# Beta and gate columns of the third layer: weights made the stationary operand, result transposed by TensorE

## Chip, cores and metric

The kernel runs on one core of a Trainium2 chip. The metric is the device time of one execution in microseconds (us); 2723.39 us before the change, the median of three runs.

## What is computed

Four transformer layers over 512 tokens of width 1024. Layers 1 and 2 are attention blocks; then 16 meta tokens are put ahead, so that layers 3 and 4 work on 528 tokens. Layer 3 is a gated delta rule with short convolutions, layer 4 a windowed attention. Each layer ends in a feed-forward part. The change touches only the two small vectors per token that layer 3's delta rule needs:

```
sizes = [D_CONV, D_CONV, D_CONV, 3 * DN_DIM, DN_DIM, DN_HEADS, DN_HEADS]
a_gate_in, a_gate_out, a_h, qkv, z, beta_raw, alpha_raw = jnp.split(h @ w_in, splits, -1)
...
beta = jax.nn.sigmoid(beta_raw)
g = -jnp.exp(a_log) * jax.nn.softplus(alpha_raw + dt_bias)
o = gated_delta_rule(padw(q), padw(k), padw(v), padw(beta), padw(g))[:, pad:]
```

With four heads, `beta_raw` and `alpha_raw` are together 8 columns of the input projection (528 tokens, contraction over 1024 features), each to be scaled by its token's reciprocal root mean square, `rstd`.

## The kernel before

Activations lie with features on partitions and tokens along the free dimension: a tensor is 8 tiles of 128 features by 528 tokens. Weights are streamed in slabs of 128 output features. SyncE loads a slab into `raw` (ring of two), ScalarE rounds it to `w_hi` (`split_hi`, L751), GpSimd makes the remainder `w_lo` (`split_lo`, L540), and TensorE multiplies (`slab`, L1130): for each of 8 feature tiles, three products (hi by hi, hi by lo, lo by hi), each in two matmuls of 264 tokens, so 48 matmuls a slab. A slab of even number accumulates in PSUM banks 0 and 1, an odd one in banks 2 and 3; VectorE reads the result out and signals `acc_free[0]` or `acc_free[1]`, on which the next slab of that parity waits. Banks 4 to 7 serve the rest.

Stage `even` is layer 3's input projection, 28 slabs in pairs q0 to q0+13. The program of each engine is written out by hand, and the engines meet only in semaphores:

- TensorE, `even` at L1323: `first_pair` (pair q0, the sums of squares between its slabs, and `turn_root`, L1164: five small plain-f32 matmuls that turn `rstd` into columns, tokens on partitions), then pairs q0+1 to q0+7 (`many`), then the 8 columns for beta and gate (L1333), a wait for VectorE (`ba_dve` 4), and then eight slabs (pairs q0+8 to q0+11), each followed by a sum of squares over `sq` (L1342), and two more pairs.
- The columns for beta and gate are computed with the activations stationary: for each of five token chunks (16 tokens and four of 128), each of 8 feature tiles and each of the three products, a 128-column piece of `h_hi` or `h_lo` is loaded as weights and 8 columns of `w_ba_hi` or `w_ba_lo` are streamed. That is 120 matmuls, into bank 4, tokens on partitions.
- VectorE, `even` at L1803: makes `rstd`, runs the convolutions on the first 12 slabs in PSUM (`conv_tile`, with `root_cols` copying the `rstd` columns once in the first tile), reads out the four `zed` slabs and rescales `x` behind them, clears `ba`, waits for the columns, scales them by `rstd_col` into `ba`, and makes two small tensors for the softplus (ending in `ba_dve` 4). Then come the convolution slabs (`prod`, `padded`, three taps, `conv_y`) with `l2_tile` between them. The first convolution slab writes its taps into banks 4 and 5.
- ScalarE, `even` at L945: SiLU of the convolved tiles, the table for exponential and logarithm, a wait for `ba_dve` 4, four small activations on the columns, and then for each of eight tiles the square `sq` (L976), the rounding of the next slab, a logarithm and an exponential.

In the rows below `ps<-w_ba_hi,h_hi` names first the streamed and then the stationary operand; `128*128 128x8` is the stationary operand's shape and then the streamed one's. `ba_done`, `ba_dve` and `ba_act` are the semaphores between the three engines on this path.

Of the kernel before, what the change touches and what calls it, by code (L numbers as in the profile page):

```python
# [17 lines left out]
P = 128  # L18
D = 1024
DT = D // P  # L20
META = 16
# [12 lines left out]
BANK = 512  # L34
# [6 lines left out]
DN_H = 4  # L41
# [150 lines left out]
def build(nc, d):  # L192
# [6 lines left out]
    with ctx:  # L199
# [71 lines left out]
        qkv = big("qkv", [P, 12, TOK], f32, wide_at[0])  # L271
        zed = big("zed", [P, DN_H, TOK])
        conv_y = big("conv_y", [P, 4, TOK])
        bias_sb = small("bias_sb", [P, 2, 2, (RPB_R - 1) * GRID], f32, 0)

        s_sb = small("s_sb", [P, 2, 2, 514])
# [41 lines left out]
        def bank(k):  # L318
            return ps[:, k * BANK:(k + 1) * BANK]
# [422 lines left out]
        def _(act):  # L742
# [202 lines left out]
            def even(st):  # L945
# [18 lines left out]
                        nc.scalar.activation(zed[:, 2 * i + s, :], zed[:, 2 * i + s, :], ACT.Silu)  # L964

                act.preload_act_table_set(ROOT_SET)
                act.wait_ge(ba_dve, 4)
                nc.scalar.activation(dn_s[:, 1, :, :], ba[:, :, 0:DN_H], ACT.Exp, scale=-1.0).then_inc(ba_act, 1)
                nc.scalar.activation(dn_s[:, 3, :, :], dn_s[:, 2, :, :], ACT.Exp).then_inc(ba_act, 1)
                nc.scalar.activation(ea[:, :], a_log, ACT.Exp).then_inc(ba_act, 1)  # L970
                act.wait_ge(ba_act, 2)
                nc.scalar.activation(dn_s[:, 3, :, :], dn_s[:, 3, :, :], ACT.Ln, bias=1.0).then_inc(ba_act, 1)

                for j in range(8):
                    s = j % 2
                    nc.scalar.activation(sq[:, s, :], qkv[:, j, :], ACT.Square).then_inc(tn_sq, 1)  # L976
                    split_hi(q0 + 9 + j // 2, s)
                    act.wait_ge(tn_ms, st.tn0 + j + 1)
                    if j >= 2:
                        act.wait_ge(tn_out, st.tn0 + j - 1)  # L980
                    nc.scalar.activation(halves_of(root[:, s, :], 2), acc(3, 2), ACT.Ln, bias=eps_col)\
                        .then_inc(tn_rt, 1)
                    act.wait_ge(tn_rt, st.tn0 + j + 1)
                    nc.scalar.activation(root[:, s, :], root[:, s, :], ACT.Exp, scale=-0.5).then_inc(tn_r, 1)
                for i in (13, 14):
                    for s in range(RING):
                        split_hi(q0 + i, s)
# [121 lines left out]
        def _(pe):  # L1109
# [213 lines left out]
            def even(st):  # L1323
                hi, lo = h_hi[st.h], h_lo[st.h]
                q0 = st.slab0 // 2
                first_pair(st, 2, hi, lo)
                many(q0 + 1, 7, 2, hi, lo)
                pe.wait_ge(ba_dve, 2)
                for c in range(5):
                    n, t0 = (META, 0) if c == 0 else (P, META + P * (c - 1))  # L1330
                    for k in range(DT):
                        for w, a in ((w_ba_hi, hi), (w_ba_hi, lo), (w_ba_lo, hi)):
                            last = nc.tensor.matmul(bank(4)[0:n, 8 * c:8 * c + 8], a[:, k, t0:t0 + n], w[:, k, :],  # L1333
                                                    start=(k == 0 and w is w_ba_hi and a is hi),
                                                    stop=(k == DT - 1 and w is w_ba_lo))
                last.then_inc(ba_done, 1)
                pe.wait_ge(ba_dve, 4)
                for j in range(8):
                    slab(q0 + 8 + j // 2, j % 2, 2, hi, lo)
                    pe.wait_ge(tn_sq, st.tn0 + j + 1)  # L1340
                    for po, to, m in chunks(2):
                        last = nc.tensor.matmul(ps[:, 6 * BANK + po:6 * BANK + po + m], ones, sq[:, j % 2, to:to + m],  # L1342
                                                start=True, stop=True)
                    last.then_inc(tn_ms, 1)
                many(q0 + 12, 2, 2, hi, lo)
# [140 lines left out]
        def _(dve):  # L1486
# [316 lines left out]
            def even(st):  # L1803
# [15 lines left out]
                def conv_tile(i):  # L1819
                    for s in range(RING):  # L1820
                        ended(i + q0, s)
                        scaled(halves_of(padded[:, s, 3:3 + TOK], 2), acc(s, 2), st.pre).then_inc(acc_free[s], 1)
                        if isinstance(i, int) and s == 0:
                            root_cols(st)
                        if not isinstance(i, int):
                            wait(ev_silu, 2 * i + s - 1)
                        taps(acc(2 + s, 2), padded[:, s, :], [dn_taps[:, 2 * i + s, k:k + 1] for k in range(4)], ev_in,
# [3 lines left out]
                for j in range(4):  # L1831
# [5 lines left out]

                fill(ba[:, :, :], 0.0).then_inc(ba_dve, 1)
                wait(ba_done, 1)
                tt(ba[0:META, 0, :], bank(4)[0:META, 0:8], rstd_col[0:META, 4:5].to_broadcast([META, 8]), ALU.mult)  # L1840
                tt(ba[:, 1:5, :], bank(4)[:, 8:40].rearrange("p (c n) -> p c n", n=8),
                   rstd_col[:, 0:4].unsqueeze(2).to_broadcast([P, 4, 8]), ALU.mult)
                tt(dn_s[:, 0, :, :], ba[:, :, DN_H:8], dt_bias.unsqueeze(1).to_broadcast([P, 5, DN_H]), ALU.add)
                stt(dn_s[:, 2, :, :], dn_s[:, 0, :, :], -1.0, dn_s[:, 0, :, :], ALU.mult, ALU.min).then_inc(ba_dve, 1)

                def l2_tile(j):
                    wait(tn_r, st.tn0 + j + 1)
# [3 lines left out]
                for j in range(4):  # L1851
                    i = q0 + 8 + j
                    ended(i, 0)
                    tt(halves_of(prod[:, :], 2), acc(0, 2), halves_of(rstd_sq[:, :], 2), ALU.mult)\
                        .then_inc(acc_free[0], 1)
                    l2_tile(2 * j)
                    ended(i, 1)
                    tt(halves_of(padded[:, 0, 3:3 + TOK], 2), halves_of(prod[:, :], 2), acc(1, 2), ALU.mult)\
# [236 lines left out]
```

## Time and profile before

| | |
|---|---|
| three timed runs, median (lowest to highest) | 2723.39 us (2719.45 to 2733.85) |
| the profiled execution's own time | 2697.41 us |
| its span, first to last instruction | 2695.6 us |
| TensorE matmul busy in the span | 2595.6 us, 96% |
| TensorE weight load busy | 2249.1 us, 83% |
| VectorE, ScalarE, GpSimd busy | 935.9 us, 966.7 us, 1220.9 us |
| mean granted TensorE clock | 0.973 of full speed |

Times inside the span are counted from its first instruction. A row of a timeline gives start, duration, engine, line, what is written from what, shapes and the number of instructions merged in it; matmuls overlap, so the distance from start to start says more than the duration. An engine's idle time before a row stands in brackets with what ended it. A clock of 1.00 is 2.4 GHz, 0.50 is 1.2 GHz. In the page's table of 40 slices the granted clock is 9 tenths or more but for some slices in the last half.

### The profile page before, as it was taken

The page shows a single profiled execution, that of the slowest core. Times are in us where ns is not written, and L with a number is a line of the kernel's source. Part 1 is how long each engine was busy: PE and PEld are TensorE (multiplying, and loading weights), DVE is VectorE, ACT ScalarE, POOL GpSimd, SP SyncE. Part 2 cuts the span into 40 slices and gives each one's busy share as a digit, 9 for nine tenths or more (in the row PEclk, how much of TensorE's full clock was granted, in tenths as well). Part 3 has the DMA queues.
Part 4 walks back from the last instruction along what each step waited for, and adds up shares of the span by engine and source line. Part 5 has one row for each costly group of instructions (what it writes and reads, how often), then busy time and mean ns, then how long its engine had stood idle before and what let it go on. Part 6 is the DMA issues. An engine that isn't in the chain of part 4 may idle for free.

```text
span 2695.6 us, 46856 instructions
## 1 busy us (share of the span) xinstructions
PE 2595.6 (96%) x16338; PEld 2249.1 (83%) x16338; DVE 935.9 (35%) x1714; ACT 966.7 (36%) x2241; POOL 1220.9 (45%) x1032
## 2 busy tenths in 40 slices
PE   7999999999998999999998887999999989999999
PEld 7767888888866888888998787999999957998897
DVE  3263221222153321226743343440442265442341
ACT  4284222332286322234323223321233467332231
POOL 4554444444573444444433453444444354444443
PEclk9999999999999999999988898999999979999999
DMA  4221232222250222222211001222222200222222
GB/s 166 78 52 67 93 106 84 93 102 84 88 85 17 94 94 100 92 100 97 84 57 56 1 17 47 86 96 84 93 98 82 71 17 17 86 93 101 86 99 96
DMA packets 80488, 212.92 MB, mean 79 GB/s; under 512 B 30336, under 2 KB 33024, under 8 KB 80384
## 3 DMA queue, kind: packets, MB, share of 16 engines
q1 hardware_dynamic: 80384, 211.56, 23.3%
q8 instruction: 62, 1.02, 0.1%
q14 instruction: 42, 0.34, 0.0%
HBM read 209.44 MB, written 2.10 MB: 78 GB/s over the span
## 4 chain that ended last, share of the span: by engine, by line
PE 90%; DVE 3%; ACT 2%; issue 2%; POOL 1%; DMA 0%; DVEq 0%; ACTq 0%; POOLq 0%; SPq 0%
PE ps L1130 78%; PE ps L1363 3%; PE ps L1279 2%; PE ps L1262 2%; PE ps L1249 1%; DVE s_sb L1540 1%; PE ps L1145 1%; ACT s_sb L850 1%; PE ps L1333 1%; POOL bias_sb L618 1%; PE ps L1283 1%; DVE s_sb L1515 0%; ACT p_t L862 0%; DMA mem_in<-mem_d 0%; PE ps L1198 0%
## 5 line engine op out<-in xcount | busy, mean ns | idle before, releaser
L540 POOL TENSOR_TENSOR w_lo<-raw,w_hi 128x512 fp32r<-128x512 f32 (+1 forms) x704 | 976.4, 1408 | 1201.3 <-ACT w_hi L751 1201.3
L751 ACT ACTIVATE w_hi<-raw 128x512 fp32r<-128x512 f32 (+1 forms) x704 | 426.4, 653 | 1365.8 <-PE ps L1130 1346.6
L1130 PE MATMUL ps<-h_hi,w_hi 128*128 128x264 f32 (+2 forms) x3216 | 900.9, 329 | 15.3 <-POOL h_lo L683 8.0
L1130 PE MATMUL ps<-h_lo,w_hi 128*128 128x264 f32 (+2 forms) x3216 | 898.7, 329 | 0.0
L1130 PE MATMUL ps<-h_hi,w_lo 128*128 128x264 f32 (+2 forms) x3216 | 896.3, 328 | 0.0
L1130 PEld LDWEIGHTS ps<-h_hi,w_hi 128*128 128x128 f32 x3216 | 546.3, 189 | 76.5 <-issue 17.0
L1130 PEld LDWEIGHTS ps<-h_lo,w_hi 128*128 128x128 f32 x3216 | 541.8, 189 | 54.9 <-issue 1.0
L1130 PEld LDWEIGHTS ps<-h_hi,w_lo 128*128 128x128 f32 x3216 | 542.5, 189 | 53.8
L1130 PE MATMUL ps<-act_lo,w_hi 128*128 128x512 f32 (+1 forms) x880 | 280.5, 351 | 0.0
L1130 PE MATMUL ps<-act_hi,w_lo 128*128 128x512 f32 (+1 forms) x880 | 279.8, 350 | 0.0
L1130 PE MATMUL ps<-act_hi,w_hi 128*128 128x512 f32 (+1 forms) x880 | 278.8, 349 | 0.0
L1515 DVE TENSOR_TENSOR x<-x,ps 128x512 f32<-128x512 f32 (+3 forms) x96 | 66.6, 693 | 441.5 <-PE ps L1130 441.5
L1130 PEld LDWEIGHTS ps<-act_hi,w_hi 128*128 128x128 f32 x880 | 153.3, 188 | 24.4
L1130 PEld LDWEIGHTS ps<-act_lo,w_hi 128*128 128x128 f32 x880 | 153.6, 188 | 24.0
L1130 PEld LDWEIGHTS ps<-act_hi,w_lo 128*128 128x128 f32 x880 | 153.9, 188 | 22.7
L1515 DVE TENSOR_TENSOR ps<-gated,ps 128x512 f32<-128x512 f32 (+1 forms) x88 | 61.6, 700 | 167.6 <-PE ps L1130 167.3
L1510 DVE SCALAR_TENSOR_TENSOR ps<-padded,vec,ps 128x528 f32<-128x528 f32 (+1 forms) x132 | 101.2, 767 | 25.2 <-issue 15.5
L634 POOL TENSOR_TENSOR h_lo<-y_sb,h_hi 128x128 fp32r<-128x128 f32 (+3 forms) x104 | 45.5, 438 | 135.4 <-ACT h_hi L886 134.9
L1262 PE MATMUL ps<-cst,s_sb 128*128 128x128 f32 (+1 forms) x568 | 97.2, 301 | 7.1 <-ACT s_sb L850 6.6
L850 ACT ACTIVATE s_sb<-s_sb,n_max 128x512 f32<-128x512 f32 (+5 forms) x176 | 97.4, 553 | 16.0 <-DVE n_max L1540 16.0
L1515 DVE TENSOR_TENSOR act_lo<-ps,act_hi 128x512 f32 (+1 forms) x88 | 61.2, 696 | 104.4 <-ACT act_hi L930 104.4
L1279 PE MATMUL ps<-p_t,v_st 128*64 128x128 f32 (+1 forms) x1136 | 96.1, 299 | 0.0
(222 smaller groups left out, 2350.7 us busy)
## 6 DMA issues: line engine op xcount, KB each, us to landing
raw<-slabs_d SPq DMA_DIRECT2D x288, 512.0 KB, 3.2
raw<-slabs_d SPq DMA_DIRECT2D x64, 704.0 KB, 4.0
rpb_raw<-rpb_d SPq DMA_DIRECT2D x24, 224.0 KB, 5.0
bias_sb<-alibi_d SPq DMA_DIRECT2D x6, 384.0 KB, 4.1
x<-x_d SPq DMA_DIRECT2D x1, 2048.0 KB, 12.6
out_d<-x SPq DMA_DIRECT2D x8, 256.0 KB, 4.5
mem_in<-mem_d SPq DMA_DIRECT2D x1, 1024.0 KB, 9.0
dn_cst<-dn_consts_d SPq DMA_DIRECT2D x1, 512.0 KB, 4.9
```

The costliest lines, as they stand in the source:

```text
L540: nc.gpsimd.tensor_tensor(w_lo[:, s, a * P:b * P], raw[:, s, a * P:b * P], w_hi[:, s, a * P:b * P].bitcast(f32), ALU.subtract).then_inc(lo ...
L618: nc.gpsimd.tensor_tensor(bias_sb[:, i % 2, h, :].rearrange("p (r c) -> p r c", c=GRID), rpb_raw[:, h, :, ::-1], grid_mask.unsqueeze(1).to ...
L634: nc.gpsimd.tensor_tensor(h_lo[st.h][:, st.y + i, q], y_sb[st.h][:, (i * nb + b) % 2, 0:c["nq"]], h_hi[st.h][:, st.y + i, q].bitcast(f32), ...
L751: nc.scalar.activation(w_hi[:, s, a * P:b * P], raw[:, s, a * P:b * P], ACT.Copy)\
L850: nc.scalar.activation(s_h, src, ACT.Exp, bias=n_max[0:p.nq, p.slot, h:h + 1], scale=sign, accum_out=p_sum[0:p.nq, p.slot, h:h + 1]).then_ ...
L1130: last = nc.tensor.matmul(ps[:, s * 2 * BANK + po:s * 2 * BANK + po + n], w[:, s, wk], a[:, k, to:to + n], start=(k == 0 and w is w_hi and ...
L1145: last = nc.tensor.matmul(out, a[:, k, t0:t0 + n], w[:, s, wk], start=(k == 0 and w is w_hi and a is hi), stop=(k == DT - 1 and w is w_lo))
L1262: last = nc.tensor.transpose(bank(4 + h)[0:n, j * P:j * P + p.nq], s_sb[0:p.nq, p.slot, h, 1 + col:1 + col + n], ident[0:p.nq, 0:p.nq])
L1279: nc.tensor.matmul(out[HD * h:HD * h + HD, 0:p.nq], v_st[0:n, p.tile_slot, vb, HD * h:HD * h + HD], p_t[0:n, p.slot, h, j, 0:p.nq], start= ...
L1363: last = nc.tensor.matmul(out[:, h, :], lhs(h), rhs(h), start=True, stop=True)
L1510: return nc.vector.scalar_tensor_tensor(*a, **kw)
L1515: return nc.vector.tensor_tensor(*a, **kw)
```

## The change

TensorE now holds the 8 weight columns stationary and streams 264 tokens per matmul, as a slab does: 48 matmuls, features (8 of them) on partitions, into banks 4 and 5. VectorE scales that by `rstd` into `ba_rows`, which is 8 partitions of `conv_y[3]`, not used yet at that point. TensorE goes on with the next slab without a wait, and behind it transposes `ba_rows` into bank 4 in five pieces. VectorE copies these to `ba` (`tokens_of_ba`) after it has read out that slab, and ScalarE's four activations (`gates`) move behind the first tile's exponential. `turn_root` and `root_cols` of this stage go away, since the scaling now takes place along the free dimension.

```diff
@@ buffers @@
+        ba_rows = conv_y[0:8, 3, :]
@@ ScalarE, even @@
                 act.preload_act_table_set(ROOT_SET)
-                act.wait_ge(ba_dve, 4)
-                nc.scalar.activation(dn_s[:, 1, :, :], ba[:, :, 0:DN_H], ACT.Exp, scale=-1.0).then_inc(ba_act, 1)
-                nc.scalar.activation(dn_s[:, 3, :, :], dn_s[:, 2, :, :], ACT.Exp).then_inc(ba_act, 1)
-                nc.scalar.activation(ea[:, :], a_log, ACT.Exp).then_inc(ba_act, 1)
-                act.wait_ge(ba_act, 2)
-                nc.scalar.activation(dn_s[:, 3, :, :], dn_s[:, 3, :, :], ACT.Ln, bias=1.0).then_inc(ba_act, 1)
+
+                def gates():
+                    act.wait_ge(ba_dve, 5)
...
                     nc.scalar.activation(root[:, s, :], root[:, s, :], ACT.Exp, scale=-0.5).then_inc(tn_r, 1)
+                    if j == 0:
+                        gates()
@@ TensorE, even @@
-                first_pair(st, 2, hi, lo)
+                first_pair(st, 2, hi, lo, cols=False)
                 many(q0 + 1, 7, 2, hi, lo)
                 pe.wait_ge(ba_dve, 2)
-                for c in range(5):
-                    n, t0 = (META, 0) if c == 0 else (P, META + P * (c - 1))
-                    for k in range(DT):
-                        for w, a in ((w_ba_hi, hi), (w_ba_hi, lo), (w_ba_lo, hi)):
-                            last = nc.tensor.matmul(bank(4)[0:n, 8 * c:8 * c + 8], a[:, k, t0:t0 + n], w[:, k, :],
-                                                    start=(k == 0 and w is w_ba_hi and a is hi),
+                for k in range(DT):
+                    for w, a in ((w_ba_hi, hi), (w_ba_hi, lo), (w_ba_lo, hi)):
+                        for po, to, n in chunks(2):
+                            last = nc.tensor.matmul(ps[0:8, 4 * BANK + po:4 * BANK + po + n], w[:, k, :],
+                                                    a[:, k, to:to + n], start=(k == 0 and w is w_ba_hi and a is hi),
                                                     stop=(k == DT - 1 and w is w_ba_lo))
                 last.then_inc(ba_done, 1)
-                pe.wait_ge(ba_dve, 4)
                 for j in range(8):
                     slab(q0 + 8 + j // 2, j % 2, 2, hi, lo)
+                    if j == 0:
+                        pe.wait_ge(ba_dve, 4)
+                        for c in range(5):
+                            n, t0 = (META, 0) if c == 0 else (P, META + P * (c - 1))
+                            last = nc.tensor.transpose(bank(4)[0:n, 8 * c:8 * c + 8], ba_rows[:, t0:t0 + n],
+                                                       ident[0:8, 0:8])
+                        last.then_inc(ba_done, 1)
@@ VectorE, even @@
                         scaled(halves_of(padded[:, s, 3:3 + TOK], 2), acc(s, 2), st.pre).then_inc(acc_free[s], 1)
-                        if isinstance(i, int) and s == 0:
-                            root_cols(st)
...
                 wait(ba_done, 1)
-                tt(ba[0:META, 0, :], bank(4)[0:META, 0:8], rstd_col[0:META, 4:5].to_broadcast([META, 8]), ALU.mult)
-                tt(ba[:, 1:5, :], bank(4)[:, 8:40].rearrange("p (c n) -> p c n", n=8),
-                   rstd_col[:, 0:4].unsqueeze(2).to_broadcast([P, 4, 8]), ALU.mult)
-                tt(dn_s[:, 0, :, :], ba[:, :, DN_H:8], dt_bias.unsqueeze(1).to_broadcast([P, 5, DN_H]), ALU.add)
-                stt(dn_s[:, 2, :, :], dn_s[:, 0, :, :], -1.0, dn_s[:, 0, :, :], ALU.mult, ALU.min).then_inc(ba_dve, 1)
+                tt(halves_of(ba_rows, 2), acc(2, 2)[0:8], halves_of(rstd[0:8, :], 2), ALU.mult).then_inc(ba_dve, 1)
+
+                def tokens_of_ba():
+                    wait(ba_done, 2)
+                    copy(ba[0:META, 0, :], bank(4)[0:META, 0:8])
+                    copy(ba[:, 1:5, :], bank(4)[:, 8:40].rearrange("p (c n) -> p c n", n=8))
+                    tt(dn_s[:, 0, :, :], ba[:, :, DN_H:8], dt_bias.unsqueeze(1).to_broadcast([P, 5, DN_H]), ALU.add)
+                    stt(dn_s[:, 2, :, :], dn_s[:, 0, :, :], -1.0, dn_s[:, 0, :, :], ALU.mult, ALU.min)\
+                        .then_inc(ba_dve, 1)
...
                     tt(halves_of(prod[:, :], 2), acc(0, 2), halves_of(rstd_sq[:, :], 2), ALU.mult)\
                         .then_inc(acc_free[0], 1)
+                    if j == 0:
+                        tokens_of_ba()
                     l2_tile(2 * j)
```

On TensorE, at the end of the old column matmuls, the order before was the following (streamed tile first, then stationary; shape is that of the output).

```order
L1333 MATMUL ps<-w_ba_hi,h_hi_49 128x8
L1333 MATMUL ps<-w_ba_hi,h_lo_50 128x8
L1333 MATMUL ps<-w_ba_lo,h_hi_49 128x8
L1130 MATMUL ps<-h_hi_49,w_hi 128x264 [waits acc_free0,lo_done,ba_dve]
L1130 MATMUL ps<-h_hi_49,w_hi 128x264
```

In the changed kernel, at the same place on TensorE and then behind the slab that follows:

```order
L1337 MATMUL ps<-h_hi_49,w_ba_hi 8x264 x2
L1337 MATMUL ps<-h_lo_50,w_ba_hi 8x264 x2
L1337 MATMUL ps<-h_hi_49,w_ba_lo 8x264 x2
L1135 MATMUL ps<-h_hi_49,w_hi 128x264 [waits acc_free0,lo_done]
...
L1135 MATMUL ps<-h_hi_49,w_lo 128x264 x2
L1347 MATMUL ps<-cst,conv_y 16x8 [waits ba_dve]
L1347 MATMUL ps<-cst,conv_y 128x8 x4
L1352 MATMUL ps<-sq,cst 128x264 [waits tn_sq]
```

The slab no longer waits for `ba_dve`; the transposes do.

On ScalarE, behind the table load, the order before:

```order
L966 ACT_TABLE_LOAD
L968 ACTIVATE dn_s<-ba 128x20 [waits ba_dve]
L969 ACTIVATE dn_s<-dn_s 128x20
L970 ACTIVATE ea<-rows 128x4
L972 ACTIVATE dn_s<-dn_s 128x20 [waits ba_act]
L976 ACTIVATE sq<-qkv 128x528
```

and in the changed kernel:

```order
L967 ACT_TABLE_LOAD
L979 ACTIVATE sq<-qkv 128x528
L752 ACTIVATE w_hi<-raw 128x512 [waits pe_done,raw_full0]
L752 ACTIVATE w_hi<-raw 128x512
L984 ACTIVATE root<-ps,vec 128x528 [waits tn_ms]
L987 ACTIVATE root<-root 128x528 [waits tn_rt]
L971 ACTIVATE dn_s<-ba 128x20 [waits ba_dve]
```

The first square now waits for nothing of the columns; the second one stands behind the four small activations.

## Rows read from the trace of the kernel before

**Rows 1.** The page: shares of busy time, and the chain that ended last.
```profile
PE 2595.6 (96%) x16338; PEld 2249.1 (83%) x16338; DVE 935.9 (35%) x1714; ACT 966.7 (36%) x2241; POOL 1220.9 (45%) x1032
...
PE 90%; DVE 3%; ACT 2%; issue 2%; POOL 1%; DMA 0%; DVEq 0%; ACTq 0%; POOLq 0%; SPq 0%
```

**Rows 2.** The chain in order of time, 1260 to 1500 us: start, duration, what.
```profile
1281.91 0.93 PE ps L1164 x10
1282.96 82.45 PE ps L1130 x672
1365.42 18.35 PE ps L1333 x120
1384.78 8.17 PE ps L1130 x48
```

**Rows 3.** Timeline of TensorE around the columns: start, duration, engine, line, operation.
```profile
1365.01 0.40 PE L1130 MATMUL ps<-h_hi,w_lo 128*128 128x264 f32 x2
1365.26 0.17 PE L1333 MATMUL ps<-w_ba_hi,h_hi 128*16 128x8 f32 x1
...
1365.88 0.25 PE L1333 MATMUL ps<-w_ba_hi,h_hi 128*128 128x8 f32 x1
...
1368.90 0.35 PE L1333 MATMUL ps<-w_ba_hi,h_hi 128*128 128x8 f32 x1
...
1384.78 0.81 PE L1130 MATMUL ps<-h_hi,w_hi 128*128 128x264 f32 x2 [1.03 <-DVE dn_s L1510]
...
1392.80 1.05 PE L1342 MATMUL ps<-sq,cst 128*128 128x264 f32 x4
1393.49 0.60 PE L1130 MATMUL ps<-h_hi,w_hi 128*128 128x264 f32 x2
```

**Rows 4.** Windows: stretch, busy of PE, PEld, DVE, ACT, POOL, granted clock, DMA share, GB/s.
```profile
1365.00:1368.90 3.90, 3.90 (x56) 3.87 (x54) 3.28 (x3) 3.38 (x5) 2.68 (x2) 1.00 0.30 117
1368.90:1389.00 20.10, 19.07 (x90) 18.98 (x90) 1.62 (x6) 1.23 (x6) 0.28 (x1) 0.50 0.07 27
```

**Rows 5.** Timeline of TensorE and VectorE around the turning of rstd, 1281 to 1283.
```profile
1281.32 0.71 DVE L1515 TENSOR_TENSOR rstd_sq<-rstd 128x528 f32<-128x528 f32 x1
1281.51 0.40 PE L1130 MATMUL ps<-h_hi,w_lo 128*128 128x264 f32 x2
1281.75 1.09 PE L1164 MATMUL ps<-cst,rstd 128*128 128x8 f32 x10
1282.11 0.71 DVE L1515 TENSOR_TENSOR padded<-ps,rstd 128x528 f32<-128x528 f32 x1
1282.96 0.48 PE L1130 MATMUL ps<-h_hi,w_hi 128*128 128x264 f32 x2
```

**Rows 6.** Timeline of GpSimd and VectorE, 1360 to 1393.
```profile
1360.35 2.99 POOL L540 TENSOR_TENSOR w_lo<-raw,w_hi 128x512 fp32r<-128x512 f32 x2 [2.88 <-ACT w_hi L751]
1366.22 2.96 POOL L540 TENSOR_TENSOR w_lo<-raw,w_hi 128x512 fp32r<-128x512 f32 x2 [2.88 <-ACT w_hi L751]
1384.55 0.18 DVE L1510 SCALAR_TENSOR_TENSOR dn_s<-dn_s 128x20 f32<-128x20 f32 x1
1392.99 0.71 DVE L1515 TENSOR_TENSOR prod<-ps,rstd_sq 128x528 f32<-128x528 f32 x1 [8.27 <-PE ps L1130]
```

**Rows 7.** Timeline of ScalarE, 1367 to 1396.
```profile
1367.73 1.28 ACT L966 ACT_TABLE_LOAD   x1
1385.12 0.22 ACT L972 ACTIVATE dn_s<-dn_s 128x20 f32<-128x20 f32 x1
1395.38 0.63 ACT L976 ACTIVATE sq<-qkv 128x528 f32<-128x528 f32 x1
```

**Rows 8.** Timeline of TensorE in layer 2's attention, eight transposes of 128 by 128.
```profile
751.95 1.09 PE L1262 MATMUL ps<-cst,s_sb 128*128 128x128 f32 x8
```

**Rows 9.** Windows of line L1283 alone (one a pair), layer 4's attention.
```profile
2170.00:2200.00 30.00, 3.45 (x8) 1.40 (x8) 0.53 0.00 1
2200.00:2270.00 70.00, 9.57 (x31) 4.25 (x31) 1.00 0.01 2
```

More of the change, by code:

```diff
@@ L966, in even @@
                 act.preload_act_table_set(ROOT_SET)
-                act.wait_ge(ba_dve, 4)
-                nc.scalar.activation(dn_s[:, 1, :, :], ba[:, :, 0:DN_H], ACT.Exp, scale=-1.0).then_inc(ba_act, 1)
-                nc.scalar.activation(dn_s[:, 3, :, :], dn_s[:, 2, :, :], ACT.Exp).then_inc(ba_act, 1)
-                nc.scalar.activation(ea[:, :], a_log, ACT.Exp).then_inc(ba_act, 1)
-                act.wait_ge(ba_act, 2)
-                nc.scalar.activation(dn_s[:, 3, :, :], dn_s[:, 3, :, :], ACT.Ln, bias=1.0).then_inc(ba_act, 1)
+                def gates():
+                    act.wait_ge(ba_dve, 5)
+                    nc.scalar.activation(dn_s[:, 1, :, :], ba[:, :, 0:DN_H], ACT.Exp, scale=-1.0).then_inc(ba_act, 1)
+                    nc.scalar.activation(dn_s[:, 3, :, :], dn_s[:, 2, :, :], ACT.Exp).then_inc(ba_act, 1)
+                    nc.scalar.activation(ea[:, :], a_log, ACT.Exp).then_inc(ba_act, 1)
+                    act.wait_ge(ba_act, 2)
+                    nc.scalar.activation(dn_s[:, 3, :, :], dn_s[:, 3, :, :], ACT.Ln, bias=1.0).then_inc(ba_act, 1)
                 for j in range(8):
```

## The prediction

> **What bounds the kernel now.** I read the page first: TensorE's matmuls are busy for 96% of the span, and the chain that ended last lies on TensorE for 90% of it [rows 1]. So time is won only where TensorE does less, idles less or runs at a higher clock. Next the chain in order of time: in layer 3's input projection it never leaves TensorE from 1281.91 to beyond 1392 us, first the turning of rstd (L1164), then 14 slabs in 82.45 us, which is 5.89 us a slab, then 18.35 us for the 120 column matmuls, then one slab that takes 8.17 us instead of 5.89 [rows 2]. The timeline shows why: the 16-token piece takes 1365.26 to 1365.88 us for 24 matmuls, 0.026 us each, the first 128-token pieces 0.11 us each, and from 1368.90 us on everything is slower [rows 3]. The windows give the reason: the granted clock is 1.00 up to there, the 2.4 GHz level, and 0.50, the 1.2 GHz level, until 1389, while the engine still counts as busy [rows 4]. It had been streaming 8 columns a matmul for 3.6 us when the clock fell, and had been running a full slab for over 4 us when it rose. At the end TensorE idles 1.03 us for VectorE's four small operations.
>
> From the first column matmul (1365.26) to the sum of squares behind the next slab (1392.80) 27.54 us pass [rows 3]. That is the stretch to re-cost.
>
> **The change, part by part.**
>
> *Removed from the path:* all 27.54 us.
>
> *Put in its place, new column matmuls:* 48, of the very shape of a slab's except that the stationary operand has 8 columns, not 128. A slab's 48 take 5.89 us [rows 2]. Above, the bound is that they run like the plain f32 matmuls of L1342, a pair in 0.69 us (1392.80 to 1393.49 [rows 3]): 24 pairs, 16.6 us. Below, that the narrow load saves all that a tiny matmul costs, 0.026 us of the slab's 0.123 us each: 4.6 us. I take 5.89, since operand types, streamed width and banks in turn are the slab's and only the load is narrower.
>
> The Trainium skill (TensorE: Matmul & The Clock Gate, section Back-to-back issue gap) gives N/2.4 + 2.5 ns for a matmul at the upper clock, so 112.5 ns for 264 columns, an estimate of 5.4 us for the 48; the slab's rows show 123 ns, with 128-column loads between. By the page the sum below would save 0.5 us more.
>
> *The slab behind it:* 5.89 us at full clock, where it took 8.02 (1384.78 to 1392.80). It no longer waits for VectorE. Its weights are there: GpSimd ends that slab's remainder at 1363.34 us and the next one's at 1369.18 [rows 6], TensorE needs them at 1371.2 and, behind slab, transposes and sum of squares, at 1378.4. The weight loads on SyncE's queue keep number and order; they had nearly stood still from 1369 to 1389 us, with a DMA share of 0.07 [rows 4], and now keep the rhythm of every other slab, in which the chain shows no wait for them.
>
> *Five transposes behind that slab:* eight larger ones take 1.09 us [rows 8], 0.136 each, so 0.7 us for five; I take 0.65, because the first piece has 16 tokens. Below: 0.026 each as in the 16-token piece, 0.1 us. Above: the ten records of L1164 with what follows them, 1.21 us (1281.75 to 1282.96 [rows 5]).
>
> For transposes the same page (section Part 4: PE-mode transpose) gives about 275 ns each inside a kernel, an estimate of 1.4 us for five; the eight in the trace started within half of that per piece. By the page the saving would be 0.7 us smaller.
>
> *Removed, turning of rstd (L1164):* the chain charges it 0.93 us, but I cost it at nothing. The slab behind it reuses banks 0 and 1 and waits for `acc_free[0]`, which VectorE gives with `padded`, from 1282.11 to 1282.82 us; TensorE's slab starts at 1282.96 [rows 5]. Without the turning TensorE will idle there instead. The gain is between 0 and 0.1 us; if VectorE were earlier, it would be the whole 1.2 us. The two copies of `root_cols` that leave VectorE come after `padded` and so don't help.
>
> *VectorE:* one operation on 8 partitions by 528 is added. I cost it as one over 128 by 528, 0.71 us, between the column matmuls' end (1371.2) and the slab's end (1377.0), where VectorE has nothing else. The new wait of TensorE, for this result before the transposes, is thus met 5 us early; without that cover it would cost 0.7 us. Behind `prod` come two copies and two small operations, about 1 us; queued behind them is `l2_tile`, which waits for ScalarE's root anyway.
>
> *ScalarE:* the first square no longer waits for the columns and can go as soon as the table is loaded (1369.01 us [rows 7]). The four small activations move between the first exponential and the second square. That square ran from 1395.38 to 1396.01 [rows 7], and the slab after which TensorE needs it ended near 1399.4 (1393.49 + 5.89); 0.6 us of activations plus 0.65 us for the transposes leave over 2 us. GpSimd and the other stages keep their order.
>
> *Sum:* 27.54 - (5.89 + 5.89 + 0.65) = **15.1 us saved**. All of it lies on the chain, so all later work moves up. Against the profiled execution's own 2697.41 us that gives 2682.3. The median of the timed runs stands 26 us above that execution, by something that both kernels have; taken off the median, 2723.39 - 15.1 = **2708.3 us**. A measurement of this kernel can tell about 0.5% from no change, 13.6 us, so the forecast lies just 1.5 us past that line.
>
> **Rivals.**
>
> *A, the clock falls all the same.* If what counts is how much of the array works, 8 columns of 128 are little. For it: the fall in the old columns, whose busy share was full while next to nothing was computed [rows 4]. Against it: there the stream was 8 wide, here it is 264 wide without a break, and the slab's own stream keeps 1.00. Price: a fall 3.6 us in, as before, doubles the last 2.25 us, and the next slab loses the 2.1 us that it lost before (8.02 against 5.89): 15.1 - 4.4 = 10.7 saved, 2712.7 us.
>
> The Trainium skill (TensorE: Matmul & The Clock Gate, Part 1) describes the gate as set by how busy the engine has lately been, and does not name the number of columns in use. By that the stream of 264 keeps the clock, and A falls.
>
> *B, narrow stationary operands run like plain f32.* The upper bound of above: 16.6 instead of 5.89, so 4.4 saved, 2719.0 us. Nothing in the trace shows 8-column f32r weights; all 1.00-clock rows of f32r speak against it.
>
> *C, slower than before: layer 4's attention stays at half clock.* In that stage the clock was 0.53 up to 2200 us and 1.00 after, though the work is the same: 8 pairs in 30 us, 3.75 us each, then 31 in 70 us, 2.26 us each [rows 9]. When it comes back seems a matter of small shifts, and this change shifts that stage by 15 us. Each further pair at half clock costs 1.49 us; from 10 pairs on the gain is gone, from 19 on the kernel is slower by over 0.5%, and with all 31 it is 46.2 - 15.1 = 31.1 us slower, 2754.5 us. Against it: dense slabs stand ahead of that stage as before.
>
> *D, its mirror:* the first 8 pairs run at full clock too: 11.9 us more saved, 2696.4 us.
>
> **How the numbers follow.** Forecast 0.68, A 0.13, B 0.05, C 0.07, D 0.07. The range goes from D's 2696.4 to a little over B's 2719.0: **2697 to 2722**. It takes in the unknown costs (columns down to 4.6 us, 1.3 more saved; transposes up to 1.21 us, 0.6 less saved) and the scatter of the three runs, which alone spans 14 us; only C lies outside. Because the forecast is so near the line, scatter decides: of the forecast's 0.68 I count 0.44 as faster by over 0.5% and 0.24 as within; D adds 0.07 and A 0.03 to faster, the rest of A, B and part of C go to within. Together: faster 0.54, within 0.5% 0.40, slower 0.06.
>
> **What would show it.** In the changed profile, from the first column matmul to the first sum of squares 12.4 us should pass. The 48 column matmuls start 0.12 us apart, and the windows over them and the next slab say clock 1.00 (0.50 there is A; a pair in 0.69 us is B). No idle time on TensorE between the columns and the slab, nor ahead of the transposes; five transposes in about 0.65 us. Around the first slab pair TensorE idles up to 1 us until `padded` ends, and that stretch is as long as before. The second square is done before the second of the eight slabs. In layer 4's attention the number of pairs at clock 0.5 tells C or D. The forecast is wrong if the span of this stage up to the delta rule shrinks by less than 14 or more than 16.5 us.

## The result, and the profile after

| | before | after |
|---|---|---|
| timed, 26 runs each: median (lowest to highest) | 2721.13 us (2687.48 to 2737.88) | 2718.51 us (2671.31 to 2720.91) |
| the profiled execution's own time | 2697.41 us | 2699.65 us |
| its span | 2695.6 us | 2697.9 us |
| mean granted TensorE clock | 0.973 | 0.966 |

The ratio after to before is 0.9886, interval 0.9842 to 0.9930: 1.1% faster, where 0.55% was forecast. It is taken over each kernel's runs within 1.5% of its own fastest, so for the changed kernel over its two lowest groups (7 runs, mean 2675.8 us), and for the old one over its three lowest (15 runs, mean 2706.7): 30.8 us, of which, by the next paragraph, only some 15.5 us are a difference between equal levels.

The runs of neither kernel scatter; they lie on levels. Before: 2687 to 2688 us (2 runs), 2698 to 2701 (7), 2719 to 2723 (6), 2734 to 2738 (11). After: 2671 to 2673 (6), 2698 (1), 2717 to 2721 (19). From lowest to lowest level the medians go from 2687.8 to 2672.3, 15.5 us less; from highest to highest from 2736.4 to 2719.0, 17.4 us less. The medians of all runs differ by only 2.6 us because the old kernel's median lies on its third level, and the new one's on its top level.

First the place of the change. The page's busy times have hardly moved, beside [rows 1]:

```profile
PE 2597.5 (96%) x16261; PEld 2243.4 (83%) x16261; DVE 935.8 (35%) x1713; ACT 967.7 (36%) x2241; POOL 1221.1 (45%) x1032
```

The chain in order of time, changed kernel, beside [rows 2]:

```profile
1284.94 82.44 PE ps L1135 x672
1367.38 5.82 PE ps L1337 x48
1373.19 5.84 PE ps L1135 x48
1379.39 1.09 PE ps L1352 x4
1380.47 5.87 PE ps L1135 x48
```

The 48 column matmuls take 5.82 us, the slab behind them 5.84. The timeline of TensorE, VectorE and ScalarE there, beside [rows 3, 6, 7]:

```profile
1367.22 0.41 PE L1337 MATMUL ps<-h_hi,w_ba_hi 128*8 128x264 f32 x2
1367.46 0.41 PE L1337 MATMUL ps<-h_lo,w_ba_hi 128*8 128x264 f32 x2
...
1373.23 0.70 DVE L1525 TENSOR_TENSOR conv_y<-ps,rstd 8x528 f32<-8x528 f32 x1 [1.30 <-PE ps L1337]
...
1378.97 0.42 PE L1347 MATMUL ps<-cst,conv_y 8*16 8x8 f32 x5
1379.32 1.16 PE L1352 MATMUL ps<-sq,cst 128*128 128x264 f32 x4
...
1380.37 0.80 DVE L1525 TENSOR_TENSOR dn_s<-ba,rows 128x20 f32<-128x20 f32 x1
1381.25 1.16 DVE L1520 SCALAR_TENSOR_TENSOR dn_s<-dn_s 128x20 f32<-128x20 f32 x1
1382.44 0.22 ACT L971 ACTIVATE dn_s<-ba 128x20 f32<-128x20 f32 x1 [0.55 <-DVE dn_s L1520]
1382.93 0.63 ACT L979 ACTIVATE sq<-qkv 128x528 f32<-128x528 f32 x1
```

The matmuls start 0.12 us apart, as a slab's do. VectorE's scaling ends at 1373.93 us, 5.0 us before the transposes want it. The second square ends at 1383.56, before the slab that ends at 1386.3. From the first column matmul (1367.22) to the first sum of squares (1379.32) 12.10 us pass, where 27.54 passed.

The windows over columns and slab, beside [rows 4] (stretch, busy of PE, PEld, DVE, ACT, POOL, granted clock, DMA share, GB/s):

```profile
1367.00:1373.00 6.00, 6.00 (x52) 4.42 (x51) 4.23 (x4) 4.15 (x6) 2.99 (x2) 1.00 0.30 107
1373.00:1379.00 6.00, 6.00 (x51) 5.86 (x50) 0.70 (x1) 0.00 (x0) 0.00 (x0) 1.00 0.16 58
```

The clock stays at 1.00, the 2.4 GHz level. And the turning of rstd is gone, with TensorE idle in its place until `padded` is there, beside [rows 5]:

```profile
1284.08 0.71 DVE L1525 TENSOR_TENSOR padded<-ps,rstd 128x528 f32<-128x528 f32 x1
1284.94 0.48 PE L1135 MATMUL ps<-h_hi,w_hi 128*128 128x264 f32 x2 [1.04 <-DVE padded L1525]
```

Why then is the profiled span 2.3 us longer? After against before: earlier stages +2.0; from the slab behind the turn to the first sum of squares -15.6 (94.45 us against 110.00); from there to layer 4's attention -3.5, of which the delta rule -2.7; that attention, from its first matmul to the next slab, +19.4 (2141.0 to 2272.9 us, 131.9, against 2158.1 to 2270.6, 112.5); the rest 0.0. The windows of one line that runs once a pair (L1288, which was L1283) answer to [rows 9]:

```profile
2150.00:2235.00 85.00, 9.95 (x23) 4.14 (x23) 0.50 0.01 5
2235.00:2280.00 45.00, 5.29 (x17) 2.33 (x17) 0.96 0.01 2
```

23 pairs in 85 us, 3.7 us each, where before 8 had been slow. In this execution rival C's mechanism took back what the change gave.

### The profile page after: what moved, and what is told of

The parts are those of the page before. It is cut to its first block, busy times and chain, and to the rows that moved or that the text cites. A ratio compares the mean times of both kernels' runs of the same rounds, so it can differ in the third digit from the quotient of the medians.

```text
span 2697.9 us, 46700 instructions
## 1 busy us (share of the span) xinstructions
PE 2597.5 (96%) x16261; PEld 2243.4 (83%) x16261; DVE 935.8 (35%) x1713; ACT 967.7 (36%) x2241; POOL 1221.1 (45%) x1032
## 4 chain that ended last, share of the span: by engine, by line
PE 91%; DVE 4%; ACT 2%; issue 2%; POOL 1%; DMA 0%; DVEq 0%; ACTq 0%; POOLq 0%; SPq 0%
PE ps L1135 78%; PE ps L1373 3%; PE ps L1284 2%; PE ps L1267 2%; PE ps L1254 2%; DVE s_sb L1550 1%; PE ps L1150 1%; ACT s_sb L851 1%; POOL bias_sb L619 1%; PE ps L1288 1%; DVE s_sb L1525 0%; ACT p_t L863 0%; DMA mem_in<-mem_d 0%; PE ps L1203 0%; PE ps L1159 0%
## 5 line engine op out<-in xcount | busy, mean ns | idle before, releaser
L1520 DVE SCALAR_TENSOR_TENSOR ps<-padded,vec,ps 128x528 f32<-128x528 f32 (+1 forms) x132 | 101.2, 767 | 28.1 <-issue 18.4
L1267 PE MATMUL ps<-cst,s_sb 128*128 128x128 f32 (+1 forms) x568 | 102.9, 317 | 5.4 <-ACT s_sb L851 4.9
L1284 PE MATMUL ps<-p_t,v_st 128*64 128x128 f32 (+1 forms) x1136 | 103.2, 314 | 0.0
```

Of the source, the lines that this page charges most:

```text
L1267: last = nc.tensor.transpose(bank(4 + h)[0:n, j * P:j * P + p.nq], s_sb[0:p.nq, p.slot, h, 1 + col:1 + col + n], ident[0:p.nq, 0:p.nq])
L1284: nc.tensor.matmul(out[HD * h:HD * h + HD, 0:p.nq], v_st[0:n, p.tile_slot, vb, HD * h:HD * h + HD], p_t[0:n, p.slot, h, j, 0:p.nq], start= ...
L1520: return nc.vector.scalar_tensor_tensor(*a, **kw)
```

## The experiments

The local saving needed no defence; what decided the time was how long layer 4's attention runs at half clock. At its start TensorE waits. The windows and the timeline of the kernel before there:

```profile
2160.00:2162.00 2.00, 1.19 (x8) 0.83 (x8) 1.66 (x6) 0.78 (x5) 2.00 (x3) 0.70 0.01 4
2162.00:2166.00 4.00, 0.00 (x0) 0.00 (x0) 3.88 (x2) 0.15 (x1) 3.92 (x5) 0.50 0.43 131
```

```profile
2160.19 4.92 POOL L540 TENSOR_TENSOR w_lo<-raw,w_hi 128x512 fp32r<-128x512 f32 x4
2160.78 0.59 PE L1249 MATMUL ps<-k_hi,q_hi 64*128 64x272 f32 x2 [2.02 <-DVE n_max L1540]
2160.82 4.88 DVE L1515 TENSOR_TENSOR s_sb<-neg_rows 128x2 f32<-128x2 f32 x1
...
2165.07 0.61 POOL L564 CAST q_hi<-qk 128x528 fp32r<-128x528 f32 x1
...
2166.75 0.59 PE L1249 MATMUL ps<-k_hi,q_hi 64*128 64x272 f32 x2 [4.78 <-DVE n_max L1540]
```

VectorE's operation on two elements a partition is stretched over 4.88 us behind four of GpSimd's (it ends at 2165.70, just as the GpSimd cast behind those four does), TensorE idles 4.78 us for it. The clock is 0.70 in the two microseconds ahead of that wait, and 0.50 through it and when work resumes. So the first theory: those two idle stretches (2.0 and 4.8 us) put the clock down, and the levels are how long it stays there.

**Idle time filled, before and after (`before_fill`, `after_fill`).** TensorE runs matmuls whose result nobody reads in the two waits:

```diff
                             step(Pair(st, g, pos))
+                            for _ in range({0: 16, 2: 40}.get(pos, 0) if g == 0 else 0):
+                                nc.tensor.matmul(bank(7 if pos else 3)[:, 256:512], h_hi[st.h][:, 7, 0:P],
+                                                 h_hi[st.h][:, 7, 0:256], start=True, stop=True)
```

> The kernel before, with 56 extra matmuls (128 by 128 stationary, 256 columns streamed, result unused) on TensorE in layer 4's attention, 16 behind the first score block and 40 behind the third, where TensorE was idle. Theory: the four levels of the run times (about 2688, 2700, 2720 and 2736 us) are one thing, the number of attention pairs of layer 4 that run at half clock, and the clock is lost in these idle stretches. Then this kernel has one level, at or a little below the lowest, 2683 to 2690 us, and the windows over layer 4's attention say 1.00 from the first pairs on. Rival: the levels come from another stage, or the clock falls for another reason; then they stay, 3 to 7 us higher by the added work.

> The changed kernel with the same 56 extra matmuls. Theory: the change itself is worth the 15.4 us that its own stretch shows, and no more; with the clock of layer 4's attention settled in both, this one is 15 to 16 us under before_fill, one level at 2667 to 2674 us. Rival: the ratio of 0.9886 is a gain of the change of some 31 us that comes partly from elsewhere; then the difference is well over 16 us.

Measured: before_fill 2687.17 us (2686.50 to 2692.05), after_fill 2671.20 (2668.79 to 2672.55), five runs each, where the kernel before, 17 runs on that chip, gave 2739.53 (2735.66 to 2744.67); ratios 0.9814 [0.9801, 0.9827] and 0.9753 [0.9740, 0.9765]. Each stays near its kernel's lowest level. The windows of before_fill over the start and the whole stage:

```profile
2162.00:2168.00 6.00, 5.66 (x48) 5.29 (x48) 5.39 (x8) 1.25 (x7) 5.92 (x7) 1.00 0.48 153
...
2156.00:2262.00 106.00, 99.13 (x941) 66.36 (x941) 73.03 (x286) 88.31 (x426) 58.79 (x105) 0.99 0.04 12
```

The levels are layer 4's attention, and with them fixed the change is worth 2687.17 - 2671.20 = 16.0 us; in the two profiled executions 15.5 of them lie in the changed stage (109.98 us in before_fill, 94.49 in after_fill). after_fill stands 2.5% under the kernel before, on a chip that showed that one at its top level alone, and leaves out none of its work.

**The changed kernel once more, and with 15 us of dense matmuls (`after_again`, `after_pad`).** Rivals: the arrival time of the stage sets the odds of the levels, or the instructions do. The padding puts the old duration back at full clock.

```diff
                 last.then_inc(ba_done, 1)
+                for i in range(126):
+                    nc.tensor.matmul(ps[:, (6 + i % 2) * BANK:(6 + i % 2) * BANK + HALF], hi[:, 7, 0:P],
+                                     hi[:, 7, 0:HALF], start=True, stop=True)
```

> The changed kernel once more, beside the others on the same chip. Both theories: two levels, near 2672 and 2719 us, with few runs between; the profile says at which pair of layer 4's attention the clock came back.

> The changed kernel with 126 dense matmuls of 264 columns behind the column matmuls, about 15.4 us at full clock, so that everything later runs at the times at which it ran before the change; result unused. Theory (the change moves layer 4's attention in time, and with it the odds of the clock coming back): the levels are again those of the kernel before, near 2688, 2700, 2720 and 2736 us. Rival (the odds hang on something else that the change did): the levels are those of the changed kernel plus 15.4 us, 2687 and 2734 us and hardly any between.

Measured: after_again 2723.20 us (2717.79 to 2724.63, six runs), ratio 0.9934 [0.9922, 0.9946], 16.3 us less; after_pad 2738.40 (2736.14 to 2745.25, twelve runs), ratio 1.0000 [0.9991, 1.0008]. On this chip all three stood at their top level, so the padded kernel returns the time, but the question of the odds is not answered: inconclusive. One thing the padded trace shows: its attention starts at 2158.3 us, where that of the kernel before starts at 2158.1, and stays at 0.50, where the other's clock came back near 2198 us. The arrival time alone, to 0.2 us, does not fix the level. after_again's profile shows what the top level is, all 37 pairs that the window holds at 0.50, 3.5 us each (L1288):

```profile
2160.00:2290.00 130.00, 16.15 (x37) 6.61 (x37) 0.50 0.00 1
```

In the next four kernels the filling stays, so that one part at a time can be read against before_fill and after_fill.

**The turning of rstd kept (`turn_kept_fill`).**

```diff
-                first_pair(st, 2, hi, lo, cols=False)
+                first_pair(st, 2, hi, lo)
```

`root_cols` also returns to VectorE's first tile.

> after_fill with turn_root and root_cols put back, so that the turning of rstd is done again though nothing reads it. Theory (the slab behind it waits for acc_free[0] in any case): 0 to 0.1 us more than after_fill's 2671.2 us, and TensorE's slab starts about 0.15 us behind the end of VectorE's first padded, with or without it. Rival (the chain of the page is right in charging L1164): about 1 us more.

Measured: 2667.03 us (2665.43 to 2667.99, four runs). In the chain, from the sums of squares at L1159 to the slab behind the turn:

```profile
1281.13 0.93 PE ps L1169 x10
1282.18 82.46 PE ps L1135 x672
```

8.92 us from L1159 (1273.26) to that slab, 8.93 in after_fill (1276.39 to 1285.32), and 94.49 us on to the first sum of squares in both. Removing the turn is worth 0.0 us. The 4 us between the kernels' medians, taken on different chips, therefore do not come from it.

**TensorE's wait kept ahead of the slab (`wait_kept_fill`).**

```diff
                 last.then_inc(ba_done, 1)
+                pe.wait_ge(ba_dve, 4)
```

> after_fill with TensorE's wait for the scaled rows put back ahead of the slab, so that the slab no longer covers VectorE's operation. Theory: 0.8 to 1.0 us idle on TensorE between columns and slab, the clock stays at 1.00, total 0.8 to 1.0 us above after_fill. Rival (an idle stretch there costs the clock): 3 us and more, with a clock of 0.50 over the next slab.

Measured: 2671.64 us (2668.17 to 2674.42). The stage takes 95.50 us against 94.49, 1.01 more. Windows over the columns, the wait, and the slab:

```profile
1366.00:1372.00 6.00, 6.00 (x51) 4.20 (x49) 4.23 (x4) 4.15 (x6) 2.99 (x2) 1.00 0.31 94
1372.00:1373.00 1.00, 0.21 (x2) 0.15 (x2) 0.70 (x1) 0.00 (x0) 0.00 (x0) 1.00 0.97 365
1373.00:1379.00 6.00, 6.00 (x51) 5.86 (x51) 0.00 (x0) 0.00 (x0) 0.00 (x0) 1.00 0.01 3
```

Hiding the transfer behind the slab is worth one microsecond in this stage; a wait of that length, with dense work before it, did not move the clock. The median stands 4.6 us above that of turn_kept_fill on the same chip. Of the 5.4 us between the two profiled executions 1.6 lie ahead of the stage and 2.9 between it and layer 4's attention; what makes those is not known.

**The old columns without the wait (`nowait_fill`).** The kernel before, filled; here only a wait is dropped.

```diff
                 last.then_inc(ba_done, 1)
-                pe.wait_ge(ba_dve, 4)
```

> before_fill without TensorE's wait for ba_dve 4 behind the old column matmuls; the slab follows at once. Theory: the 1.03 us of idle time go, all else stays, and the following slab still runs at half clock: 2686.1 us. Rival (the idle stretch keeps the clock down longer): 3 us less, with the clock back to 1.00 early in the slab.

Measured: 2683.92 us (2683.51 to 2684.96), 3.3 under before_fill, which ran on another chip. The stage, which compares better, takes 107.77 us against 109.98: 2.2 saved, between theory (1.0) and rival (3). First the chain of nowait_fill, then that of before_fill:

```profile
1369.60 18.11 PE ps L1336 x120
1387.70 7.23 PE ps L1130 x48
```

```profile
1365.57 18.22 PE ps L1336 x120
1384.81 8.30 PE ps L1130 x48
```

The idle 1.0 us is gone, and the slab is 1.07 us shorter: its clock rose within 1390 to 1391 us (0.80 there), some 3 us after its start, in before_fill within 1389 to 1390 (0.66), nearly 5 us after. That the missing gap is the reason is likely, but rests on one execution of each. A slab at full clock takes 5.84.

**The old columns spread between slabs (`spread_fill`).** Activations stay stationary; the pieces are put behind slabs, to keep each 8-wide burst short.

```diff
-                many(q0 + 1, 7, 2, hi, lo)
+                many(q0 + 1, 5, 2, hi, lo)
                 pe.wait_ge(ba_dve, 2)
+                slab(q0 + 6, 0, 2, hi, lo)
+                pe.wait_ge(ev_silu, 11)
                 for c in range(5):
+                    if c < 3:
+                        slab(q0 + 6 + (c + 1) // 2, (c + 1) % 2, 2, hi, lo)
```

> before_fill with the five pieces of the old column matmuls (activations stationary, 8 columns streamed) set behind the last three slabs ahead of them, the last three pieces in a row, and a wait for ScalarE's last tile ahead. Same matmuls, other neighbours. Theory (the old order paid for the clock): the two pieces between slabs, 2.7 us each, run at clock 1.00 and save 2 times 2.4 us, since 24 matmuls at half clock take 5.1 us; the rest of the loss stays in part, because three pieces still stand together. Total 2679 to 2683 us against before_fill's 2687.2. Rival (8 streamed columns cost the clock wherever they stand): the clock is 0.50 in every piece and the slabs between, total above 2687.

Measured: 2683.55 us (2681.47 to 2685.97), stage 107.86 us, 2.1 saved, where the theory had 4.8 for the first two pieces alone and the rival nothing. The chain, and the windows over the first piece, the start of the slab behind it, and the second piece:

```profile
1355.82 2.93 PE ps L1341 x24
1358.75 8.68 PE ps L1130 x48
1367.43 2.57 PE ps L1341 x24
1370.00 5.98 PE ps L1130 x48
1375.99 8.42 PE ps L1341 x72
```

```profile
1355.80:1358.70 2.90, 2.90 (x26) 2.90 (x24) 2.67 (x3) 2.22 (x4) 2.07 (x2) 0.86 0.29 109
1358.70:1361.00 2.30, 2.30 (x12) 2.30 (x12) 1.43 (x1) 0.00 (x0) 0.88 (x1) 0.50 0.14 23
...
1367.40:1370.00 2.60, 2.60 (x26) 2.60 (x25) 2.44 (x2) 1.15 (x2) 1.76 (x2) 1.00 0.00 0
```

The same piece cost the clock once and not the next time, so neither theory nor rival holds: 24 matmuls at full clock take 2.57 us, 0.107 us each, 8 columns wide, where 264 columns take 0.12. That prices the old columns at a clock of 1.00: four pieces of 2.57 us and the 16-token one of 0.62 [rows 3] are 10.9 us. So of the 15.4 us saved, by this estimate, about 5.0 are the shape (10.9 against 5.9), 7.6 the clock under the columns (18.5 against 10.9), 2.1 the clock under the slab and 1.0 the wait, less 0.35 for the transposes.

**One of the two fillings alone (`after_fill16`, `after_fill40`).** `{0: 16}` leaves the 4.8 us wait empty, `{2: 40}` the 2.0 us one.

> after_fill with the 16 extra matmuls behind the first score block alone. Theory (the clock of layer 4's attention is lost in the idle stretch of 4.8 us behind the third score block): it is lost again, total 2715 to 2725 us or one of the lower levels in between, and the clock falls while TensorE idles there. Rival (the first stretch, 2 us, starts the fall): as after_fill, 2671 us.

> after_fill with the 40 extra matmuls behind the third score block alone. Theory: the long stretch is the one that matters, 2671 us as after_fill. Rival: the first stretch of 2 us counts too, and some runs fall to half clock, 2715 to 2725 us.

Measured: after_fill16 2719.38 us (2715.00 to 2721.79), ratio 0.9937 [0.9911, 0.9962], the top level; after_fill40 2668.83 (2666.13 to 2672.43), 0.9756 [0.9733, 0.9779], the lowest. Windows of after_fill16, through the long wait and then the stage:

```profile
2142.00:2144.00 2.00, 0.00 (x0) 0.00 (x0) 2.00 (x1) 0.00 (x0) 2.00 (x2) 0.86 0.00 0
2144.00:2146.00 2.00, 0.00 (x0) 0.00 (x0) 1.89 (x1) 0.00 (x0) 1.92 (x4) 0.50 0.74 260
...
2160.00:2260.00 100.00, 100.00 (x598) 63.60 (x596) 46.12 (x197) 62.67 (x295) 40.03 (x75) 0.50 0.00 1
```

and of after_fill40:

```profile
2138.00:2144.00 6.00, 5.47 (x28) 5.18 (x29) 5.66 (x7) 0.94 (x5) 5.92 (x6) 0.50 0.29 89
2144.00:2145.00 1.00, 1.00 (x8) 1.00 (x7) 0.62 (x4) 0.97 (x6) 1.00 (x2) 0.69 0.91 221
2145.00:2245.00 100.00, 94.06 (x888) 62.22 (x887) 63.29 (x270) 85.31 (x415) 48.88 (x94) 0.98 0.01 5
```

Either wait alone can put the clock down. The 40 matmuls do more than bridge: run at half clock, they brought it back. The attention's own matmuls, small and mixed, did not in 100 us, although TensorE counts as busy in all 100. In the profiled executions of the unfilled kernels the same kind of work did bring it back, near 2198 us before and 2235 after, 40 and 94 us into the stage; what decides when was not found.

**The cause of the long wait taken away (`after_sink`, `after_sink_fill16`).** The stretched operation takes the maximum of a value with itself, a copy with two inputs in SBUF. A reduction over its one element reads one input:

```diff
-                        tt(s_sb[:, p.slot, :, 0:1], sink, sink, ALU.max)
+                        reduce(s_sb[:, p.slot, :, 0], sink, AX.X, ALU.max)
```

> The changed kernel, no extra matmuls, but the two-element operation that puts the sink logits into s_sb on VectorE is a reduction with one SBUF input, not an elementwise maximum of two. Same result. Theory (that operation took 4.88 us in layer 4's first pairs because its two inputs from SBUF had to wait for GpSimd's four operations in a row, and this is what idles TensorE for 4.8 us): it takes 0.2 us there, the idle stretch of TensorE shrinks to under 1 us, the clock mostly survives, total 2664 to 2672 us, with perhaps some runs at half clock because the first idle stretch of 2 us stays. Rival (VectorE waits for GpSimd whatever it reads): the operation still takes over 4 us, and the run times are those of the changed kernel, 2672 and 2719 us.

> after_sink with the 16 extra matmuls behind the first score block, which cover the idle stretch of 2 us. Theory: no idle stretch of over 1 us is left at the start of layer 4's attention, one level, 2662 to 2669 us, under after_fill by some 4 us since TensorE also waits less. Rival as for after_sink: 2715 to 2722 us, as after_fill16.

Measured: after_sink 2713.45 us (2711.12 to 2715.04), ratio 0.9903 [0.9887, 0.9920]; after_sink_fill16 2712.29 (2710.92 to 2716.42), 0.9907 [0.9890, 0.9924]. Timeline of after_sink:

```profile
2141.23 4.95 POOL L541 TENSOR_TENSOR w_lo<-raw,w_hi 128x512 fp32r<-128x512 f32 x4
2141.38 0.39 PE L1254 MATMUL ps<-k_hi,q_hi 64*128 64x272 f32 x2 [1.59 <-DVE n_max L1550]
2141.43 0.16 DVE L1545 TENSOR_REDUCE s_sb<-neg_rows 128x2 f32<-128x2 f32 x1
```

Beside the same four GpSimd operations the copy now takes 0.16 us: this operation was the cause of the long wait. (The new one reads one input and is also another kind of operation; the run does not separate the two.) The time is not: the lowest level did not come, since the clock fell in the short waits that were left (0.51 in the window from 2142 to 2144 us). With the first of them filled as well, the wait moved to the next tile, where GpSimd was behind (timeline and windows of after_sink_fill16):

```profile
2147.42 0.18 PE L1254 MATMUL ps<-k_hi,q_hi 64*16 64x16 f32 x2 [3.19 <-POOL k_lo L589]
```

```profile
2145.00:2149.00 4.00, 1.58 (x14) 1.11 (x16) 1.05 (x5) 0.98 (x5) 3.25 (x8) 0.86 0.26 99
2149.00:2237.00 88.00, 88.00 (x523) 55.81 (x521) 35.41 (x173) 55.59 (x261) 34.97 (x64) 0.50 0.01 1
```

From attention's first matmul to the next slab, at half clock, after_sink_fill16 takes 147.8 us against 151.9 in after_fill16, and after_sink 148.1 against 152.0 in after_again: the shorter operation is worth 4 us. The 7.1 us between the medians of the first two mix in two chips.

## Why the prediction failed, point by point

The new time's median, 2718.5 us, lies inside the range, 10 us from the forecast, by luck of the levels: most runs stood on the top one. The 1.1% of the ratio is twice the 0.55% forecast. Half of its 30.8 us is the change; the other half is how the two kernels' runs fell on their levels, which the sum had at nothing.

- *New column matmuls, 5.89 us:* 5.82. Rivals A (the clock falls) and B (narrow stationary operands run like plain f32) are both out: the shape `128*8 128x264` starts every 0.12 us at clock 1.00. The Trainium skill (TensorE: Matmul & The Clock Gate, Part 1) had spoken against A, and the trace agrees. The Trainium skill's formula of 112.5 ns, which it gives for a matmul by itself, is under the measured 121 (5.82 us / 48).
- *The slab behind it, 5.89:* 5.84, with no wait. wait_kept_fill puts the worth of the hidden transfer at 1.0 us, the idle time ahead of the old slab; the 2.1 us that the old slab itself lost were clock, as the prediction had read [rows 2, 4].
- *Five transposes, 0.65:* 0.35 from start to start (1378.97 to 1379.32), 0.07 each; the bound of 0.1 us from the 16-token piece was nearer than the row of large transposes. The Trainium skill's 275 ns each would have been 1.4 us.
- *Turning of rstd, nothing:* 0.0, shown by turn_kept_fill.
- *VectorE and ScalarE:* hidden as argued, though VectorE's two small operations took 0.80 and 1.16 us, where 1 us was allowed for them and two copies together.
- *Sum, 15.1 saved:* 27.54 - 12.10 = 15.4 in the profile; 16.0 between before_fill and after_fill, 16.3 between the two kernels at top level. All local terms together were 0.3 us off. The prediction's own sign held as well: up to the end of its last slab the stage shrank by 15.4 us (1284.94 to 1451.28 against 1282.96 to 1464.67), between its 14 and 16.5.

**The step that failed** is the one behind the sum: "The median of the timed runs stands 26 us above that execution, by something that both kernels have; taken off the median". That something is layer 4's attention, whose length at half clock puts a run of either kernel on one of three or four levels up to 49 us apart, and the two kernels do not share them out alike: 11 of 26 runs at the top before, 19 of 26 after. The prediction had read [rows 9], described this in rivals C and D and priced each slow pair, yet gave both together 0.14 and treated the levels as scatter around the forecast. What the runs showed in its place: between equal levels the change is worth 15.5 to 17.4 us, and the level of a run adds 0 to 49. The profiled execution after is C (23 slow pairs for 8), six of the 26 runs are, by their times, D's sort (its price set against the profiled execution is 2697.4 - 15.1 - 11.9 = 2670.4 us, and they stand at 2671 to 2673), and the forecast's own case, the same number of slow pairs as before, need not have been the likeliest at all. The three timed runs shown before lay on two levels 10 to 14 us apart and the profile on a third, 22 us lower; that was the warning. The right forecast would have been 15 to 16 us between equal levels, and for the median or the ratio a statement of which level each kernel falls on.

Two things had been looked for only as prices, not as causes. That "dense slabs stand ahead of that stage as before" was no argument: what puts the clock down stands inside the stage, the two waits that [rows 9] do not show and that the timeline 10 us earlier would have.

**Open:** whether the change itself moves the odds of the levels (top level in 19 runs of 26 against 11), or only the arrival time does, or neither. after_pad was to tell, but on its chip no kernel without filling left the top level; at equal arrival the trace of the kernel before had its clock back after 40 us and that of after_pad not in the whole stage, so something besides the arrival time counts. Nor was it tried to remove both waits by reordering GpSimd's work rather than filling them. And between the first sum of squares and layer 4's attention the profiled executions of before and before_fill take 765.2 and 765.3 us, all twelve others 760.8 to 763.7, nowait_fill and spread_fill with the old columns among them. That difference is thus not the new columns'; where it comes from was not looked for.

## What to carry to other kernels

Where few output columns are wanted, make them the stationary operand and stream the tokens: here 48 matmuls of 264 columns took 5.8 us, where 120 of 8 columns took 18.4 and at full clock would still have taken an estimated 10.9; the transfer back cost 0.35 us behind a slab. Before a saving of 0.5% is forecast, lay the timed runs out and ask whether they are scatter or levels; if levels, find the stretch that makes them and forecast within a level. And where a stage of small mixed matmuls begins with a wait of TensorE, fill that wait with dense matmuls: here it was worth 52 us against the changed kernel's top level on the same chip (2723.2 to 2671.2) for 56 instructions, over three times what the change gave; the 40 matmuls in the longer wait alone did as much (2668.8).

## What the runs showed of the hardware beyond what was expected

- Half clock can last. With TensorE counted busy for 100 of 100 us, attention's small matmuls left the clock at 0.50 (after_fill16), and 40 matmuls of `128*128 128x256`, begun at half clock, brought it back (after_fill40). A pair costs 3.5 to 3.7 us there against 2.26.
- Identical bursts of 24 matmuls 8 columns wide lost the clock in one place (0.86 over the piece, then 0.50) and kept it in the next (1.00), both between full slabs (spread_fill). Ahead of the first stood 12 slabs at full clock, ahead of the second a slab of which most ran at half. The burst's length alone does not decide; what else does was not found.
- A VectorE maximum over two elements with two inputs in SBUF took 4.88 us beside a row of GpSimd operations, and a reduction with one input 0.16 us. The Trainium skill (SBUF — State Buffer, Terms) says that VectorE and GpSimd share a port pair that one of them holds exclusively for a whole instruction while the other blocks; both runs agree, but the operation was held up by several GpSimd instructions in a row, not by one. The 0.80 and 1.16 us of the two small operations beside `w_lo`, 0.18 us for the second of them before [rows 6], fit the same: the two `w_lo` end at 1382.37 us, the second small operation at 1382.41.
- The stationary operand's width, 8 or 128 columns, changes nothing in the pace of f32r matmuls streaming 264: 5.82 and 5.84 us for 48.
